# Attention scores in two row tiles of TensorE, and the values of one attention branch in column tiles

### Which function is being tuned?

```python
# second mixers, first branch (gqa): 8 query heads, 2 key heads, 64 channels
sc = jnp.einsum('bqkgd,bskd->bkgqs', qi, k, preferred_element_type=jnp.float32) * scale
p = jax.nn.softmax(sc, axis=-1).astype(v.dtype)
return jnp.einsum('bkgqs,bskd->bqkgd', p, v)
...
# second mixers, second branch (diff): 4 heads with two maps each
sc = jnp.einsum('bqmhd,bsmhd->bmhqs', qi, k, preferred_element_type=jnp.float32) * scale
p = jax.nn.softmax(sc + bias[None, None], axis=-1)
w = (p[:, 0] - lam * p[:, 1]).astype(v.dtype)
return jnp.einsum('bhqs,bshe->bqhe', w, v)
...
# then, in the second mixers
ya = gqa_attention(qa, ka, va) @ w_ba
od = rms_norm_2(od, subln_g) * (1.0 - lam_init)
yb = od.reshape(b, s, B_WIDTH) @ w_bb
g = jax.nn.sigmoid(n @ w_gate + b_gate)
ga, gb = jnp.split(g, N_BRANCH_2, axis=-1)
return (ga * ya + gb * yb) @ w_o
```

### What was edited?

The score products of even heads now use partitions 0 to 63 and those of odd heads partitions 64 to 127, with the keys' other half no longer read, and the even and odd heads write to different banks; this holds for all groups of the second mixers and the first four of each first mixer. The order of the four maps in a group changes with it. In gqa the probabilities are scaled by VectorE before they are turned, and the values are computed by channels, with the values as weights (64 channels in each of two column tiles) and the turned probabilities of two heads streaming past; the result lies as the output product wants it, so that its turns and VectorE's division go, and ScalarE copies it out. The cut diff (counts of signals and some waits are left out):

```diff
+        PLACE = (0, 2, 1, 3)
+        BANKS_AB = (4, 5, 2, 3, 6, 7, 0, 1)
...
+                def by_channels(b):
+
+                    e.wait_ge(*s_pv(st, 6 + 2 * b))
+                    e.activation(MT[:, 0:4, b * P:b * P + P], PS[:, 6, :].rearrange("p (c n) -> p c n", c=4),
+                                 ACT.Copy).then_inc(s_oTc.sem, 1)
+
                 copies(6)
                 gate(u)
+                by_channels(0)
                 for b in range(2):
-                    turned_o(1, b, b + 1)
+                    turned_o(b)
                 copies(7)
                 gate(u + 1)
-                for b in range(2):
-                    turned_o(0, b, b + 3)
+                by_channels(1)
...
-                            w = s4[:, r::2, :]
+                            w = s4[:, 2 * r:2 * r + 2, :]
...
-                    if kind != "diff":
-                        return
-                    so = 320 + 8 * (b * 2 + u)
+                    so = (320 if kind == "diff" else 264) + 8 * (b * 2 + u)
                     sm = SM[:, so + 4:so + 8]
                     e4 = PB[:, i % 2, :].rearrange("p (j n) -> p j n", j=4)
                     e.wait_ge(*s_ex(st, i + 1))
                     e.reciprocal(sm, sm).then_inc(*v.up())
                     e.wait_ge(*v.last())
-                    e.tensor_scalar(sm[:, 2:4], sm[:, 2:4], NLAM, None, MUL).then_inc(*v.up())
+                    if kind == "gqa":
+                        e.tensor_tensor(e4, e4, bc(sm, [P, 4, 256], (2,)), MUL).then_inc(s_post.sem, 1)
+                        return
+                    e.tensor_scalar(sm[:, 1:4:2], sm[:, 1:4:2], NLAM, None, MUL).then_inc(*v.up())
                     for r in range(2):
                         e.wait_ge(*v.last())
-                        e.tensor_scalar(e4[:, 2 + r, :], e4[:, 2 + r, :], sm[:, 2 + r:3 + r], None, MUL).then_inc(*v.up())
+                        e.tensor_scalar(e4[:, 2 * r + 1, :], e4[:, 2 * r + 1, :], sm[:, 2 * r + 1:2 * r + 2], None,
+                                        MUL).then_inc(*v.up())
                         e.wait_ge(*v.last())
-                        w = e.scalar_tensor_tensor(out=e4[:, r, :], in0=e4[:, r, :], scalar=sm[:, r:r + 1],
-                                                   in1=e4[:, 2 + r, :], op0=MUL, op1=ADD)
+                        w = e.scalar_tensor_tensor(out=e4[:, 2 * r, :], in0=e4[:, 2 * r, :], scalar=sm[:, 2 * r:2 * r + 1],
+                                                   in1=e4[:, 2 * r + 1, :], op0=MUL, op1=ADD)
...
-                    if kind == "diff":
-                        e.wait_ge(*s_pv(st, i + 1))
-                        e.tensor_copy(OD[:, b, u * 256:u * 256 + 256], PS[:, 6, u * 256:u * 256 + 256]).then_inc(s_o.sem, 1)
-                        return
-                    so = 264 + 8 * (b * 2 + u)
-                    sm = SM[:, so + 4:so + 8]
-                    e.wait_ge(*s_ex(st, i + 1))
-                    e.reciprocal(sm, sm).then_inc(*v.up())
-                    e.wait_ge(*v.last())
-                    e.tensor_tensor(OA[:, b, u * 256:u * 256 + 256].rearrange("p (h d) -> p h d", d=64),
-                                    PS[:, 6, u * 256:u * 256 + 256].rearrange("p (h d) -> p h d", d=64),
-                                    bc(sm, [P, 4, 64], (2,)), MUL).then_inc(s_o.sem, 1)
+                    e.tensor_copy(OD[:, b, u * 256:u * 256 + 256], PS[:, 6, u * 256:u * 256 + 256]).then_inc(s_o.sem, 1)
...
-                    if i >= 3:
+                    if 3 <= i < 7:
                         evacuate(i - 3)
                     if i == 6:
                         norm_od()
+                post(7)
                 copies(6)
-                evacuate(5)
                 copies(7)
-                evacuate(6)
-                evacuate(7)
...
-                        rhs = KC[:, u, j % 2, 0:15] if kind == 0 else KZ1[:, kind - 1, u, j % 2, 0:nk]
-                        w = mm(s4[:, j, 0:nk], QT[:, h // 2, b * P:b * P + P], rhs, True, True)
+
+                        r = slice(64 * (j % 2), 64 * (j % 2) + 64) if i < 4 else slice(0, P)
+                        rhs = KC[:, u, j % 2, 0:15] if kind == 0 else KZ1[r, kind - 1, u, j % 2, 0:nk]
+                        w = mm(s4[:, PLACE.index(j), 0:nk], QT[r, h // 2, b * P:b * P + P], rhs, True, True)
...
                         e.wait_ge(*s_q(st, 4))
                         e.wait_ge(*s_k(st, 8))
                     for j in range(4):
+
+                        r = slice(64 * (j % 2), 64 * (j % 2) + 64)
                         if kind == "diff":
                             pr = 2 * (j // 2) + u
-                            lhsT, rhs = QT[:, 4 + pr, b * P:b * P + P], KD[:, pr, j % 2, :]
+                            lhsT, rhs = QT[r, 4 + pr, b * P:b * P + P], KD[r, pr, j % 2, :]
                         else:
-                            lhsT, rhs = QT[:, (4 * u + j) // 2, b * P:b * P + P], KA[:, u, j % 2, :]
-                        w = mm(PS[:, 2 * (i % 2) + j // 2, (j % 2) * 256:(j % 2) * 256 + 256], lhsT, rhs, True, True)
+                            lhsT, rhs = QT[r, (4 * u + j) // 2, b * P:b * P + P], KA[r, u, j % 2, :]
+                        at = j // 2 * 256
+                        w = mm(PS[:, 2 * (i % 2) + j % 2, at:at + 256], lhsT, rhs, True, True)
                     w.then_inc(s_sc.sem, 1)
 
                 def turn_p(i):
                     nj = 2 if i < 4 else 4
-                    if i < 4:
-                        e.wait_ge(*s_post(st, i + 1))
-                    else:
-                        e.wait_ge(*s_ex(st, i + 1))
+                    e.wait_ge(*s_post(st, i + 1))
                     for kc in range(2):
                         if i:
                             e.wait_ge(*(s_pta if kc else s_ptv)(st, i))
                         else:
                             e.wait_ge(*s_q(st, 3 + kc))
                         for j in range(nj):
-                            w = e.transpose(PS[:, 4 + kc, j * P:j * P + P],
-                                            PB[:, i % 2, j * 256 + kc * P:j * 256 + kc * P + P], ident)
+                            at = (512 if i < 4 else 256) * j + kc * P
+                            w = e.transpose(PS[:, 4 + kc, j * P:j * P + P], PB[:, i % 2, at:at + P], ident)
                         w.then_inc(s_pT.sem, 1)
 
                 def values(i):
                     kind, b, u = GROUPS2[i]
                     e.wait_ge(*s_ptv(st, i + 1))
                     e.wait_ge(*s_pta(st, i + 1))
-                    if i:
+                    if i == 0:
+                        e.wait_ge(*s_k(st, 8))
+                    elif i <= 4:
                         e.wait_ge(*s_o(st, i))
-                    else:
-                        e.wait_ge(*s_k(st, 8))
-                    for j in range(2 if kind == "diff" else 4):
-                        for kc in range(2):
-                            lhsT = PTB[:, i % 2, kc * 512 + j * P:kc * 512 + j * P + P]
-                            if kind == "diff":
-                                h = 2 * u + j
-                                o, rhs = PS[:, 6, h * P:h * P + P], PRB[:, kc, 1792 + h * P:1920 + h * P]
-                            else:
-                                h = 4 * u + j
-                                o, rhs = PS[:, 6, h * 64:h * 64 + 64], PRB[:, kc, 640 + u * 64:704 + u * 64]
-                            w = mm(o, lhsT, rhs, kc == 0, kc == 1)
+                    elif i == 6:
+                        e.wait_ge(*s_oTc(st, 1))
+                    order = itertools.product(range(2), range(2))
+                    for kc, j in ((y, x) for x, y in order) if kind == "diff" else order:
+                        if kind == "diff":
+                            h = 2 * u + j
+                            w = mm(PS[:, 6, h * P:h * P + P], PTB[:, i % 2, kc * 512 + j * P:kc * 512 + j * P + P],
+                                   PRB[:, kc, 1792 + h * P:1920 + h * P], kc == 0, kc == 1)
+                        else:
+
+                            at = kc * 512 + 256 * j
+                            w = mm(PS[64 * j:64 * j + 64, 6, 256 * u:256 * u + 256],
+                                   PRB[:, kc, 640 + u * 64:704 + u * 64], PTB[:, i % 2, at:at + 256], kc == 0, kc == 1)
                     w.then_inc(s_pv.sem, 1)
 
-                def turn_o(src, b):
+                def turn_o(b):
...
-                        e.wait_ge(*s_oTc(st, 2))
+                        e.wait_ge(*s_oTc(st, 3))
                         e.wait_ge(*s_pta(st, 8))
                         e.wait_ge(*s_gat(st, 16))
                     for k, wk in ((1, wbb), (0, wab)):
                         if k == 0 and q == 0:
-                            for b in range(2):
-                                e.wait_ge(*s_o(st, 6 + 2 * b))
-                                turn_o(OA, b)
                             e.wait_ge(*s_oTc(st, 4))
                         for cc in range(4):
```

(60 more changed lines are left out.)

### Where does the old version spend its time?

One profiled execution on the slowest core, in us unless ns is written; L12 is line 12 of the kernel. 1 busy time (PEld: TensorE's weight loads), 2 busy tenths in 40 slices (PEclk: granted clock), 3 DMA queues, 4 the chain that ended last, 5 costly groups with the idle time before them and its releaser, 6 DMA issues.

```text
span 3016.1 us, 40818 instructions
## 1 busy us (share of the span) xinstructions
PE 2888.1 (96%) x17886; PEld 1795.8 (60%) x17886; DVE 1241.2 (41%) x2259; ACT 420.6 (14%) x1055; POOL 152.7 (5%) x221
## 2 busy tenths in 40 slices
PE   7799999799999999999998999999999999989998
PEld 5567776543333333333333877586887877577876
DVE  4747775731000000000101676153676776152544
ACT  4430003430000000000000100131101101131100
POOL 6200004200000000000000000000000000000000
PEclk9889999889999999999999999999999999999999
DMA  6237864217999999999998575413774874413542
GB/s 224 86 112 254 276 226 157 107 56 277 380 367 392 358 372 382 376 384 356 376 387 307 206 262 176 173 65 113 256 267 161 282 268 168 147 56 126 162 163 88
DMA packets 266316, 704.99 MB, mean 234 GB/s; under 512 B 9286, under 2 KB 132439, under 8 KB 241556
## 3 DMA queue, kind: packets, MB, share of 16 engines
q1 hardware_dynamic: 225072, 622.39, 56.3%
q10 hardware_dynamic: 38036, 75.61, 7.1%
q0 software_dynamic: 3024, 4.31, 0.5%
HBM read 698.07 MB, written 1.05 MB: 232 GB/s over the span
## 4 chain that ended last, share of the span: by engine, by line
PE 88%; DVE 8%; ACT 2%; DMA 2%; issue 1%; DVEq 0%; POOL 0%; SPq 0%; ACTq 0%
PE PS L1941 85%; DVE PS L1439 1%; DMA ring<-in_w_in_dram 1%; PE PS L2378 1%; DMA ring<-in_moe_w_up_dram 1%; PE PS L2208 0%; DVE SM L1566 0%; PE PS L1977 0%; DVE SM L1823 0%; DVE GS L1492 0%; ACT R L1097 0%; PE PS L2586 0%; DVE PS L1820 0%; DVE R L1414 0%; DVE R L1417 0%
## 5 line engine op out<-in xcount | busy, mean ns | idle before, releaser
L1941 PE MATMUL PS<-ring,R 128*32 128x256 f32 (+2 forms) x3616 | 711.2, 489 | 0.6 <-ACT R L985 0.6
L1941 PEld LDWEIGHTS PS<-ring,R 128*32 128x32 f32 (+2 forms) x3616 | 287.1, 137 | 385.4 <-issue 354.1
L1941 PE MATMUL PS<-XT,ring 128*128 128x128 f32 (+1 forms) x2624 | 396.3, 309 | 9.7 <-ACT GS L1077 7.9
L1941 PEld LDWEIGHTS PS<-XT,ring 128*128 128x128 f32 x2624 | 364.5, 194 | 61.0 <-issue 31.0
L1941 PE MATMUL PS<-ring,GS 128*64 128x384 f32 (+4 forms) x2176 | 305.2, 527 | 0.8 <-ACT XT L1005 0.8
L1941 PE MATMUL PS<-ring,KZ 128*64 128x512 f32 (+3 forms) x2048 | 301.9, 543 | 0.6 <-DMA ring<-in_moe_w_up_dram 0.6
L1941 PEld LDWEIGHTS PS<-ring,GS 128*32 128x32 f32 (+1 forms) x2176 | 103.3, 122 | 197.4 <-issue 192.4
L1941 PEld LDWEIGHTS PS<-ring,KZ 128*64 128x64 f32 (+1 forms) x2048 | 99.5, 123 | 197.1 <-issue 190.5
L1941 PE MATMUL PS<-R,ring 128*128 128x128 f32 x1856 | 216.7, 275 | 0.0
L1941 PEld LDWEIGHTS PS<-R,ring 128*128 128x128 f32 x1856 | 211.9, 192 | 0.0
L1712 DVE TENSOR_TENSOR QT<-QT,PS 128x1536 f32<-128x1536 f32 (+1 forms) x16 | 24.9, 1554 | 439.0 <-PE PS L1941 439.0
(11 more groups left out here) (351 smaller groups left out, 2721.8 us busy)
## 6 DMA issues: line engine op xcount, KB each, us to landing
ring<-in_moe_w_gate_dram SPq DMA_DIRECT2D x32, 2048.0 KB, 11.2
ring<-in_moe_w_up_dram SPq DMA_DIRECT2D x32, 2048.0 KB, 11.0
ring<-in_moe_w_down_dram SPq DMA_DIRECT2D x32, 2048.0 KB, 10.8
ring<-in_moe_w_gate_dram SPq DMA_DIRECT2D x32, 1536.0 KB, 11.2
ring<-in_moe_w_up_dram SPq DMA_DIRECT2D x32, 1536.0 KB, 6.9
ring<-in_moe_w_down_dram SPq DMA_DIRECT2D x32, 1536.0 KB, 8.9
ring<-in_ffn_wg_dram SPq DMA_DIRECT2D x44, 1024.0 KB, 5.5
ring<-in_ffn_wu_dram SPq DMA_DIRECT2D x44, 1024.0 KB, 8.5
```

The lines of the kernel that those rows point to most:

```text
L1941: return e.matmul(o, lhsT, rhs, start=first, stop=last)
```

### How long did it take before?

| what | us |
|---|---|
| time, median of three runs | 3022.71 |
| time of the profiled execution | 3018.76 |
| span of the profiled execution | 3016.1 |
| TensorE busy (PE), 96% of the span | 2888.1 |
| VectorE busy (DVE), 41% | 1241.2 |
| ScalarE busy (ACT), 14% | 420.6 |
| first mixers, idle time of PE ahead of the turns of probabilities (L2208), until ScalarE | 19.3 |
| the same, until VectorE | 15.4 |
| second mixer of the last layer, 2650 to 2745 us: PE waits for ScalarE's gate (L1077) | 4.0 |

### What was expected?

It took TensorE as the bound except where VectorE sets the pace: 12 us less 4 leaves 8 us per second mixer, 16 us for two, plus 2 us in the first mixers, 18 us; predicted 3005 us, range 2994 to 3017.

### What happened to the run time?

New time over old: 0.995, so faster.

The changed kernel took 3006.51 us (median of four runs, 3004.64 to 3008.83) beside 3022.93 us for the kernel before (four runs): 16.4 us less, ratio 0.995, 95% interval 0.9935 to 0.9965. In another series of runs it took 3005.93 us beside 3020.84 us, ratio 0.9948 (0.9934 to 0.9963).

A forecast was written before the change was run, and what follows sets the result against it.

The forecast's parts named there:

- a score group saves 0.87 us: Second mixers' scores on TensorE: row tiles run side by side as column tiles do, about 0.87 us per group, 7.0 us per mixer.
- the first groups, paced by VectorE, give back 1.7 us: First score groups of a second mixer: VectorE's bias, maximum and scaling set the pace, so 1.7 us of the saving returns.
- The value groups and the end: Second mixers: four value groups save 3.5 us; dropping the output's turns and the 0.74 us copy wait saves 1.6 us net.
- the scaling on VectorE: Second mixers, ahead of the turn waiting 1.89 us: about 1.22 us of scaling; 1.7 us not gained, some 0.6 us more lost.
- The first mixers were to give 2 us of 7: First mixers, four groups each in row tiles: 7 us at most in all, counted as 2 because TensorE idles between stages.
- The way to a slower kernel: Row tiles run one after the other, longer VectorE chain stretches waits, clock falls more often: about 3029 us; slower: 0.05.

### Why the time was forecast right and its parts were not

The forecast of 3005 us met 3006.51 us, but two terms of it erred in opposite directions, so that it came this close is in part luck. The main cause of the gain is the values' part of the change in the second mixers, not the row tiles. With row tiles alone, in both kinds of mixers, and the values by tokens as before, the kernel took 3013.78 us, 0.9987 of the time before (0.9978 to 0.9995), against 0.995 (0.9935 to 0.9965) for the whole change. With the second mixers' scores put back over all 128 partitions and everything else changed, it still took 3006.71 us, 0.9966 of the time before. From a second mixer's first score pass to its first branch's output products, called its stretch here, that kernel took 87.12 and 87.15 us, against 92.37 and 93.97 us before and 85.70 and 86.87 us with the whole change (86.94 and 86.82 us in a second trace of it). Of the 13.8 us that the whole change takes out of the two stretches, 12.1 come with the values' part alone, 1.6 of them by a difference of the clock that the third point tells.

- That a score group saves 0.87 us is the step that failed. It took half of the passes' time, because two row tiles would run side by side as column tiles do. The tiles do run side by side: the passes of a group start in pairs 7 ns apart, and eight passes more in one run cost 0.86 us instead of 1.73. But some 0.35 us per group go where TensorE enters and leaves row tiles: from the gate's chunk ahead of the seventh group to the values behind it the kernel took 6.16 us before and 5.65 us after, a gain of 0.5 us. Issuing two products of the same tile in turn left a group at 1.07 us, so the order of products isn't the cause. The Trainium skill, in "TensorEngine Tiling (Array Packing)", Tiling Modes, states: "Changing tiling mode (not just tile) drains the TensorE". The trace is in line with it by the 0.35 us per group, though no run here shows that a drain is what takes them.
- That the first groups, paced by VectorE, give back 1.7 us was right in kind and too small. From the end of the first group's scores, VectorE's biases and maxima, ScalarE's exponentials and its first gate behind them took 7.8 us with full rows and with row tiles alike. So TensorE, ready earlier, waited 3.33 us for that gate instead of 2.65 us. In the changed kernel the clock was low behind that wait: the next sixteen passes took 5.41 and 6.62 us in its two second mixers, at mean granted clocks of 0.68 and 0.55, and 5.2 to 6.7 us in all ten traced cases of a wait of 3.25 to 3.33 us for this gate, but in only one of six with 2.65 or 2.66 us (5.34 us; the others 3.72 us). With full rows in these two groups alone the clock stayed at full speed there, and the part up to the third group got 0.7 to 2.1 us shorter per mixer than in the two traces of the changed kernel; the whole kernel took 3002.36 us beside 3005.93 us, with overlapping intervals. So row tiles, counted at about 4.4 us per mixer net, added 0.2 to 1.4 us to the values' part, and alone, with the values by tokens, the stretches were 0.5 and 2.1 us shorter than before.
- The value groups and the end were to save 3.5 and 1.6 us per mixer, and the scaling on VectorE was to take back 2.3 us, 0.9 of it from the scores: 3.6 us net. Measured were 5.3 and 6.8 us. The end gave 1.8 us. The scaling did delay the seventh group's turns, by 1.3 us (9.89 to 11.14 or 11.24 us from the eighth scores), and the one wait there grew to 4.32 us. What the forecast left out is that the wait for ScalarE's copy of 1.13 us right behind the old one vanished, since ScalarE is done by then, and that TensorE came back to full clock sooner: 3.4 us at half speed instead of 6.9 us, though 6.3 us in one mixer of the second trace; what decides that is not shown. From those turns to the turns of the second branch the kernel took 10.8 us before, 7.2 us with the values' part and 11.9 us with row tiles alone. In the last layer 1.6 of the 6.8 us are not the values' doing: there the first gate's chunk had met the low clock before the change, and did not in the run with full rows.
- The first mixers were to give 2 us of 7. From the first scores to the first output products the first of them took 48.98 us before and 46.1 to 47.3 us in the six traces with row tiles there, the second 48.92 us and 48.8 to 49.0 us. But in those six the clock fell behind a wait of 3.33 us for ScalarE some 320 us later, and the work there took 10.33 us instead of 8.64, so that 1.7 us of the gain were lost again. With full rows in the first mixers again the kernel took 3008.17 us, 1.7 to 2.2 us above the changed one by the medians and some 6 us by the ratios, so what they hold in the end stays open.
- The way to a slower kernel was to be row tiles that run one after the other and a clock that falls more often. The first half did not happen. The second did in the first groups, and it took back much of the row tiles' gain, but the values' part carried the sum.

The stretches and the first mixers add up to 13.8 + 1.7 = 15.5 us, near the 16.4 us by the medians, but the two profiled executions differ by only 11.3 us in span. So 4.2 us were lost elsewhere, 1.7 of them behind the wait named above; the rest has no cause shown. How much of the total time the row tiles are worth stays open within a few microseconds: the ratios 0.9948 with them and 0.9966 without have overlapping intervals.

### What carries over to other kernels?

Price a tiled group with its neighbours, not by its passes: each run of row tiles cost some 0.35 us beyond its passes here, so short runs of half-height passes between full-width ones keep little, and two groups in one run keep more. Before making an engine faster, look at what it waits for next: the time won ahead of a fixed wait lengthens the wait, and a longer wait can cost the clock behind it, so that slower scores there gave the shorter mixers in the traces. Where a sum comes out right, test its parts: here one term came to less than half of its forecast and the other was half as large again or more.

### What did the runs show of the hardware?

Two row tiles keep working side by side even when the program issues two products of one tile and then two of the other: a group stayed at 1.07 us, and its passes started in pairs 13 ns apart, against 7 ns when the tiles alternate. A run of passes in two row tiles has a cost of its own of some 0.2 us inside it, 0.1 us ahead and 0.05 us behind it (1.06 us for 8 passes, 1.92 us for 16; the chunk ahead took 3.66 us instead of 3.56, the turns behind 0.93 us instead of 0.87). The clock was low behind all ten waits of 3.25 to 3.33 us for the first gate, and behind one of six of 2.65 or 2.66 us. The length of a wait doesn't decide alone: behind one of 3.33 us near 480 us the granted clock stayed at 1.00 in two traces and fell to 0.50 in the six others.
